# A decoder layer on eight cores: the work at the start (input normalisation, K and V) and at the end (last norm, output) arranged in another way

**Profiler page.** One profiled execution on the slowest core, in us unless ns is written; L12 is line 12 of the kernel. 1 busy time (PEld: TensorE's weight loads), 2 busy tenths in 40 slices (PEclk: granted clock), 3 DMA queues, 4 the chain that ended last, 5 costly groups with the idle time before them and its releaser, 6 DMA issues.

```text
span 1453.4 us, 27316 instructions; the slowest of 8 cores (1446.0 to 1453.4 us)
## 1 busy us (share of the span) xinstructions
PE 1403.2 (97%) x11164; PEld 1039.8 (72%) x11164; DVE 950.0 (65%) x1683; ACT 551.7 (38%) x1213; POOL 459.2 (32%) x529
## 2 busy tenths in 40 slices
PE   5999999999999999999999999999999999999995
PEld 4785555565677777777777777777777777777454
DVE  3745563576534369778778778777877655566856
ACT  2424441444333335443344344344344222222235
POOL 0000221132243303223223223223223645566455
PEclk9999999999999999999999999999999999999998
DMA  8858436143689966545545455464444998584607
GB/s 178 221 103 160 85 77 118 37 72 82 122 183 188 197 123 135 136 99 114 124 107 117 118 113 113 105 144 91 75 77 103 260 240 227 90 216 85 110 0 261
DMA packets 49566, 189.11 MB, mean 130 GB/s; under 512 B 4832, under 2 KB 21728, under 8 KB 40416
## 3 DMA queue, kind: packets, MB, share of 16 engines
q0 software_dynamic: 15840, 98.92, 39.8%
q1 hardware_dynamic: 33600, 88.45, 19.8%
HBM read 249.42 MB, written 40.77 MB: 200 GB/s over the span
## 4 chain that ended last, share of the span: by engine, by line
PE 84%; DMA 7%; DVE 5%; ACT 2%; issue 1%; SPq 0%; POOL 0%; DVEq 0%; ACTq 0%; POOLq 0%
PE psb L214 83%; DMA arena<-xt 4%; DVE arena L239 4%; DMA arena<-goa 2%; ACT arena L235 2%; DVE arena L258 1%; DMA arena<-wd 1%; SPq L209 0%; POOL arena L239 0%; DVE psb L239 0%; DVE arena L251 0%; PE psb L218 0%; ACT arena L263 0%; ACT L235 0%; ACT psb L235 0%
## 5 line engine op out<-in xcount | busy, mean ns | idle before, releaser
L214 PE MATMUL psb<-arena 128*128 128x288 f16 (+9 forms) x11092 | 1400.7, 288 | 32.8 <-DMA arena<-win 15.0
L214 PEld LDWEIGHTS psb<-arena 128*128 128x128 f16 (+2 forms) x11092 | 1035.3, 98 | 391.5 <-issue 17.4
L239 DVE TENSOR_TENSOR arena<-psb,arena 128x288 f32<-128x288 f32 (+14 forms) x809 | 349.7, 452 | 357.2 <-PE psb L214 325.2
L239 POOL TENSOR_TENSOR arena<-arena 128x288 f32<-128x288 f32 (+11 forms) x398 | 395.4, 1015 | 388.6 <-ACT arena L235 235.5
L239 DVE TENSOR_TENSOR arena<-arena 128x1024 f16<-128x1024 f16 (+15 forms) x538 | 413.6, 781 | 54.4 <-ACT arena L235 41.8
L263 ACT COPY arena<-psb 128x289 f32<-128x289 f32 (+2 forms) x502 | 196.3, 396 | 499.4 <-PE psb L214 443.6
L235 ACT ACTIVATE arena<-arena 128x1184 f32<-128x1184 f32 (+16 forms) x359 | 270.5, 785 | 281.7 <-DVE arena L239 239.7
L258 DVE SCALAR_TENSOR_TENSOR arena<-arena 128x1184 f32<-128x1184 f32 (+2 forms) x136 | 157.5, 1159 | 49.5 <-ACT arena L235 47.0
L209 POOL DMA_DIRECT2D arena<-wu x22 | 11.7, 531 | 248.8 <-DVE arena L258 225.8
L235 ACT ACTIVATE arena<-psb,arena 128x256 bf16<-128x256 f32 (+5 forms) x168 | 64.7, 475 | 67.1 <-PE psb L214 66.9
L209 POOL DMA_DIRECT2D arena<-wg x22 | 12.9, 586 | 155.7 <-PE psb L214 155.7
(11 more groups left out here) (15 smaller groups left out, 25.1 us busy)
## 6 DMA issues: line engine op xcount, KB each, us to landing
arena<-wg POOLq DMA_DIRECT2D x22, 1024.0 KB, 9.8
arena<-wu POOLq DMA_DIRECT2D x22, 1024.0 KB, 8.0
arena<-win POOLq DMA_DIRECT2D x17, 1024.0 KB, 11.8
acs<-arena SPq DMA_DIRECT2D x16, 1008.0 KB, 3.9
arena<-acs SPq DMA_DIRECT2D x16, 1008.0 KB, 23.5
arena<-wd POOLq DMA_DIRECT2D x16, 768.0 KB, 12.3
arena<-wd POOLq DMA_DIRECT2D x16, 640.0 KB, 7.8
arena<-x2s SPq DMA_DIRECT2D x16, 576.0 KB, 22.4
```

Of the source, the lines that this page charges most:

```text
L214: return self.add("pe", lambda: nc.tensor.matmul(out, lhsT, rhs, start=start, stop=stop, **kw), [lhsT, rhs], [out])
L239: return self.add(eng, lambda: eo.tensor_tensor(out=out, in0=in0, in1=in1, op=op), [in0, in1], [out])
```

**Starting point.**

| | us |
|---|---|
| median of three runs | 1455.34 |
| the profiled execution | 1454.45 |
| span of its slowest core | 1453.4 |
| spans of the eight cores | 1446.0 to 1453.4 |
| TensorE busy | 1403.2 (97%) |
| VectorE busy | 950.0 (65%) |
| ScalarE busy | 551.7 (38%) |
| GpSimd busy | 459.2 (32%) |

**Task.**

```python
def _rmsnorm(x, g):
    xf = x.astype(jnp.float32)
    y = xf * lax.rsqrt(jnp.mean(xf * xf, axis=-1, keepdims=True) + EPS) * g.astype(jnp.float32)
    return y.astype(x.dtype)

def _layer(x, ...):
    h = _rmsnorm(x, g_attn_norm)
    q, k, v, gate_b, gate_c, u_in = jnp.split(h @ w_in, SPLITS, axis=-1)
    attn = attend_fn(q, k, v, attn_sinks)        # window 128, ALiBi, sinks
    conv_out, conv_state = _causal_dwconv(gate_c * u_in, conv_prev, conv_w)
    sconv = gate_b * conv_out
    mixed = jnp.concatenate([_rmsnorm(attn, g_out_attn), _rmsnorm(sconv, g_out_conv)], axis=-1)
    x = x + mixed @ w_out
    h = _rmsnorm(x, g_ffn_norm)
    a, ffn_state = _causal_dwconv(h @ w_gate, ffn_prev, ffn_conv_w)
    x = x + (jax.nn.silu(a + ffn_conv_b) * (h @ w_up)) @ w_down
    return x, k, v, conv_state, ffn_state

y_prompt = _rmsnorm(yp, g_final)
y_sample = _rmsnorm(ys, g_final)
```

**Modification.** In the ramp, `warm` and its 40 matmuls are gone; in `kv`, the norm sum is in `rstd1` again and comes straight behind K, then the columns, then all of V; tiles 1 to 4 do one chunk of K after the other. `S4` is one buffer. The second table (`cfC`) is loaded ahead of tile 2's input, slot 2's weights wait for the second quarter of tile 1, not the third, and norm1(4) stands behind kv(3).

In the tail, a one-element Ln stands ahead of round 3. Two squares of each of the last two rows (`o_ > 5`, P4) go from GpSimd to VectorE. `fin0` runs two rows in every step from the first. The square sums of two rows are one instruction over two banks (6 and 7), so `last_mm` has banks 2 to 5, two pairs in place of three. The last sum has four matmuls, into bank 6. ScalarE applies g_final only to rows 0 to 3; for rows 4 to 15 it is inside the last multiply (`stt`), one row at a time, and `ye` is sent in eight pieces.

```diff
-        S4 = [V(O_Z + 57344 + i % 2 * 12352, [4, b - a]) for i, (a, b) in enumerate(LX)]
+        S4 = [V(O_Z + 57344, [4, b - a]) for a, b in LX]
...
+            T.mm(psb[bank][:, 0:W], onesf, S4[t][:, 0, :])
...
-        wput(2, WR4B[2], win_d[2], after=[xq(1, 2)])
+        T.dma("sp", cfC, cf_d[:, V_N:])
+        wput(2, WR4B[2], win_d[2], after=[xq(1, 1)])
         xload(2, after=[xq(1, 3)])
-        T.dma("sp", cfC, cf_d[:, V_N:])
...
         def kv(t):
-            pk = [psb[nb()] for _ in range(2)]
-            for q in range(4):
-                for pc in range(2):
-                    k_mm(pk[pc], pc, t, 4 * q, 4 * q + 4)
-            p = [k_task(pc, t, pk[pc]) for pc in range(2)]
-            vs = [i for i, (c0, c1) in enumerate(VT) if LX[t][0] <= c0 < LX[t][1]]
-            a, b = LX[t]
-            bank = nb()
-
-            def ssum():
-                T.mm(psb[bank][:, 0:b - a], onesf, S4[t][:, 0, :])
-                rstd1(t, bank)
-
-            if t == 0:
-                warm(14)
-                ssum()
-                flush(p)
-                warm(8)
-                rcol1(t, bank)
-                warm(18)
-                flush([v_task(i) for i in vs])
-                return
-            pv = [v_task(vs[0])]
-            ssum()
+            if t:
+                p = [k_task(0, t), k_task(1, t)]
+            else:
+                pk = [psb[nb()] for _ in range(2)]
+                for q in range(4):
+                    for pc in range(2):
+                        k_mm(pk[pc], pc, 0, 4 * q, 4 * q + 4)
+                p = [k_task(pc, 0, pk[pc]) for pc in range(2)]
+            rstd1(t, nb())
             flush(p)
-            pv += [v_task(i) for i in vs[1:]]
-            rcol1(t, bank)
-            flush(pv)
+            flush([v_task(i) for i, (c0, c1) in enumerate(VT) if LX[t][0] <= c0 < LX[t][1]])
...
-        norm1(4)
         kv(3)
+        norm1(4)
...
-                    sq_acc(dst, a3[h], o_ == 0 and name in ("P2", "P7"), "pool", R3T)
+                    sq_acc(dst, a3[h], o_ == 0 and name in ("P2", "P7"), "dve" if o_ > 5 and name == "P4" else "pool", R3T)
...
+        T.act(small[:, 29:30], epsc, AF.Ln)
...
-        accp = psb[1][:, 0:R3W]
+        accp = pair(6, R3W)
...
-            b = 2 + 2 * (m % 3)
+            b = 2 + 2 * (m % 2)
...
-            if 0 < m < 7:
-                for _ in range(3 if m % 3 == 1 else 2):
-                    if nxt < 16:
-                        fin0(nxt)
-                        nxt += 1
-                for c in range(2):
-                    T.tt("dve", acc0[:, 0] if m == 6 and c else accp, accp, sq[:, c], ALU.add)
+            for _ in range(2):
+                fin0(nxt)
+                nxt += 1
             if m == 0:
-                T.copy("dve", accp, sq[:, 0])
-                T.tt("dve", accp, accp, sq[:, 1], ALU.add)
-            if m < 7:
+                T.copy("dve", accp, sq)
+            elif m < 7:
+                T.tt("dve", acc0 if m == 6 else accp, accp, sq, ALU.add)
+            if m < 2:
                 for oc in (2 * m, 2 * m + 1):
                     x3 = rowt(oc)
                     T.act(x3, x3, AF.Copy, scale=col(V_GN + oc))
...
-        ps = psb[0][:, 0:R3W]
-        for i, s_ in enumerate((acc0[:, 0], sqp[1][:, 0], sqp[1][:, 1])):
-            T.mm(ps, onesf, s_, start=(i == 0), stop=(i == 2))
-        rP = psb[1][:, 0:R3W]
+        ps = psb[6][:, 0:R3W]
+        for i, s_ in enumerate((acc0[:, 0], acc0[:, 1], sqp[1][:, 0], sqp[1][:, 1])):
+            T.mm(ps, onesf, s_, start=(i == 0), stop=(i == 3))
+        rP = psb[7][:, 0:R3W]
...
         fin1("pool", 0, 2)
-        fin1("dve", 8, 4)
         fin1("pool", 2, 2)
-        fin1("dve", 4, 4)
-        out1(0, 2)
-        out1(8, 4)
-        fin1("dve", 12, 2)
-        out1(4, 4)
-        out1(2, 2)
-        for oc in (14, 15):
+        for oc in range(4, 16):
             T.stt("dve", rowt(oc)[:, 0], rv["dve"][:, 0], col(V_GN + oc), rowt(oc)[:, 0], ALU.mult, ALU.mult)
-        out1(12, 4)
+            if oc % 2:
+                out1(oc - 1, 2)
+            if oc == 7:
+                out1(0, 2)
+            if oc == 11:
+                out1(2, 2)
```

More of the change, by code:

```diff
@@ L527, in rstd1 @@
             T.act(r1q[:, q0 - 126:b - 126], ln[:, q0 - a:], AF.Exp, scale=-1.0)
-        def rcol1(t, bank):
-            a, b = LX[t]
             tl = [i for i, (c0, c1) in enumerate(VT) if a <= c0 < b]
@@ L567, in k_mm, with k_task @@
                 T.mm(ps[:, 0:b - a], wk(0, k, pc), hT[:, k, a:b], start=(k == 0), stop=(k == 15))
[L569 to L575, removed]
+        def k_task(pc, t, ps=None):
             a, b = LX[t]
+            if ps is None:
+                ps = psb[nb()]
+                k_mm(ps, pc, t)
             def post():
@@ L660, in build_nc @@
             qs(t, (2, 3))
+        kv(3)
         norm1(4)
-        kv(3)
         qs(3, (0, 1))
@@ L1733, in build_nc @@
                     T.act(hc(sq)[:, c:c + 1], rowt(14 + c), AF.Square)
-                for _ in range(2):
-                    fin0(nxt)
-                    nxt += 1
-            if 0 < m < 7:
-                for _ in range(3 if m % 3 == 1 else 2):
-                    if nxt < 16:
-                        fin0(nxt)
-                        nxt += 1
-                for c in range(2):
-                    T.tt("dve", acc0[:, 0] if m == 6 and c else accp, accp, sq[:, c], ALU.add)
+            for _ in range(2):
+                fin0(nxt)
+                nxt += 1
             if m == 0:
-                T.copy("dve", accp, sq[:, 0])
-                T.tt("dve", accp, accp, sq[:, 1], ALU.add)
-            if m < 7:
+                T.copy("dve", accp, sq)
+            elif m < 7:
+                T.tt("dve", acc0 if m == 6 else accp, accp, sq, ALU.add)
+            if m < 2:
                 for oc in (2 * m, 2 * m + 1):
```

**Estimate beforehand.** TensorE, busy 1403 of 1453 us, was taken as the bound, so only the program's two ends counted. Ramp +10.3 and tail -3.5 gave +6.8 us, median 1462.1; 8-in-10 range 1456.5 to 1466.5.

**After the run.** The edit hardly moved the run time (+0.43%).

The changed kernel takes 1461.35 us (median of 4 runs, 1459.99 to 1463.39) against 1455.07 us (1454.45 to 1456.41): the ratio is 1.0043, 95% interval 1.0026 to 1.006, which is 6.3 us slower. 1462.1 was forecast.

The account below looks back on a forecast made before the run.

Parts of the forecast that it names:

- the ramp: Start of the program, up to attention: later tiles less a hidden part of a DMA wait, +10.3 us, lowest +4.0, highest about +15.
- the tail: End of the program: scale 4.0 us sooner, output DMA starts and ends sooner, -3.5 us, bounds -1 and -5.5.
- Rival B: Ramp's loss mostly hidden: clock stays up at tile 0, `goab` hides 3.5 us more; about 1456.5 us, chance 0.14.
- C: Rival: tail gives only -1, as TensorE waits for VectorE's adds or `yt` pieces delay the output; 1464.6 us, chance 0.17.
- D: Rival, faster: arrival of x sets the ramp's chain, ramp +0.9, tail gives 5; 1451.2 us, chance 0.07.
- Tile 0: Ramp, V without fillers: 2.0 us for a slower clock and 0.7 for `cfC`; tile 1's squares go from 34.6 to 37.3.
- The 0.7 us for `cfC`: Ramp, tile 0: the 248 KB table travels beside slot 1's weights, which arrive about 0.7 us later.
- Tiles 1 to 3: Ramp, K then columns then V: cumulative delays of +5.0, +7.1 and +7.1 us after these tiles.
- The waits of 1.1 us: Ramp, tiles 1 to 4: TensorE idles about 1.1 us between norm sum and column matmuls, four times.
- Tile 4: Ramp: squares behind kv(3) hold up TensorE, done at 106.0 us against 94.7, cumulative delay +11.3 us.
- the cover which goes: Ramp, tile 4: squares ahead of kv(3) had 10 us of work over them; behind it, just 3.5 us of Q matmuls.
- goab: Start of attention: of the 3.5 us wait for this DMA, 1.0 us is taken back, bounds 0 and 3.5.

**Why the prediction was right, point by point.**

**The outcome and the balance.** +6.8 us was forecast (1462.1), +6.3 measured. The ramp was put at +10.3 and the tail at -3.5; the marks say +8.9 and -3.3, and the runs of the halves +9.3 and -3.6. That the total came out within 0.5 us is in part luck: by the marks the ramp was put 1.4 us too high, and 0.7 us of the untouched middle, which the sum does not have and no run explains, makes up for half of it. Rival B (the ramp's loss hidden), C (tail -1) and D (faster) fall.

**Tile 0.** This is the term that was too large. V 2.0 us slower by the clock was right: 1.3 to 2.4 in the changed kernel. That the fillers are the cause is shown by the run without them, and that it is the clock by the rows at 0.50 and the pace. The 0.7 us for `cfC` can't be seen: the V matmuls start at 27.1 to 30.1 us, before at 28.5 to 30.7, so 0.7 us sooner in the mean. No run moves `cfC` alone. The last V copy is 1.1 us later in the mean, not 2.7.

**Tiles 1 to 3.** The column copies were expected near 49.3, 65 and 87 and came at 48.8, 64.4 and 85.8, early by what tile 0 had been overrated. Taken tile by tile, with V, the steps are +2.3, +2.2 and +0.2 us, where the sum has 2.3, 2.1 and 0. The waits of 1.1 us are four of 1.0 and a fifth at tile 0.

**Tile 4.** The time was right: +4.2 over tile 3 was forecast. From tile 3's column copy to tile 4's it is now 16.2 us, 11.5 before, +4.7. On core 4, where it is 15.6, this is made of the waits for hT (1.3), for the sum of squares (0.5) and for ScalarE (1.0), and of K matmuls that follow VectorE chunk by chunk; on the other seven cores (15.8 to 16.5) the granted clock falls once more, to 0.57 to 0.77 in the window of 4 us that shows it most, which the sum did not have. So tile 4's squares do hold up TensorE, as the prediction says. What it says wrongly is why the time is lost: it puts the whole down to the squares moving behind kv(3), "the cover which goes". The experiments say that this move by itself costs 0.6 us in the old order, and in the new order saves 2.3. What goes is the cover by V: with half of V ahead of the norm sum and half ahead of the columns, late squares hide; with all of V behind, they hide at neither tile 3 nor tile 4. The step that failed is the comparison of one edit at a time with a kernel in which the other edits were not yet made.

**goab.** The sum took back 1.0 us. From the end of kv(4) to attention it was 31.4 us and is 29.7 (counting V's 3.5), so 1.6 us came back. Of this 1.2 is the wait for `goab`, of which 0.2 us on one core is left, and most of the rest a wait for a weight DMA near 111 us (0.6 in the mean before, none now), which the sum did not have. The 3.5 us in the earlier trace rows was the largest of eight: the mean over the cores was 1.2.

**The tail.** TensorE as the bound with a step of 2.9 us: yes, VectorE's adds are 2.94 apart (1439.64, 1442.58). The scale 4.0 us sooner: 25.0 us behind the first add, where core 2 had 29.7 and the mean of the cores was 29.1, so 4.7 and 4.1. The twelve multiplies 5.3 us: 5.19. The first `ye` issue 26.8 us behind the first add: 26.6. The end of the output by -3.5: -3.3. The two square sums moved to VectorE, costed at nothing, hold up TensorE by 0.2 us, as VectorE waits for ScalarE's square and frees the bank later. Three of the 4.0 us were the sum in its own bank (1433.6 and not 1436.58), and the run with the bank alone shows 0.6 us: what the scale gains is lost behind the output DMA unless the `yt` rows come sooner as well. Two small misreadings did no harm. VectorE does not work from 1411 to 1436.5 without a pause: behind the first add it stands idle for 4.5 us, until 1416.46, while the chain runs over ScalarE's table load. And 2.36 MB at 302 GB/s take 7.8 us, not 7.6.

**What to carry to other kernels.**

When several edits of one order of work come together, price them against the order that stands at the end, and not each against the kernel before: the same move of one tile's squares cost 0.6 us in one order and, read from the marks, gained 2.3 in the other. In a tail, look first at the engine that finishes last, here the output DMA: time won on the chain ahead of it counts only as far as the last bulk transfer is issued sooner. And a wait read on the slowest core is that core's; take the mean over the cores before it goes into a sum.

**What was not expected of the hardware.**

The granted clock followed the pattern of short waits, and not only their sum. With K by quarters and V behind, it was low for about 10 us at tile 1 and for 3 to 7 us more at tile 2 on seven of eight cores; TensorE's waits around tile 1 on core 2 were 2.2, 0.9, 1.3 and 1.0 us. With K by chunks they were 3.1, 1.3 and 1.0 us, the same 5.4 in sum, but the low stretch lasted 3 to 7 us and was over when most of V ran, tile 2 ran at 1.00 on seven of eight cores, and attention started 3.5 us sooner. Core 0 did not follow wholly (0.70 in 64 to 68 us), and what decides between the two patterns was not settled.

And V of tile 0 took the same 5.55 us on 71 of 72 cores in the profiled executions of nine kernels with fillers, against a spread from 6.9 to 8.4 us without: the fillers bought not only time but evenness among the cores. The exception, core 1 with the early Ln, shows where this ends. Its weights came late, at 30.85 us, TensorE stood idle for 2.8 us behind the last filler, and V took 7.2 us:

```profile
30.85 8.87 PE L214 MATMUL psb<-arena 128*2 128x256 bf16 x64 [2.81 <-DMA arena<-win]
```
